# A two-model forward pass on one core: four phases start with two blocks in turn, four seams work in halves and carry 28 extra products

### Which function is being tuned?

```python
        x = x + conv_glu_ffn(rms_norm(x, g_ffn[l]), w_up[l], conv_w[l], conv_b[l], w_down[l])
    return rms_norm(x, g_final)
...
        u = rmsnorm(h, ff1_pre_g[i])
        h = h + 0.5 * rmsnorm(swiglu(u, ff1_w_gate[i], ff1_w_up[i], ff1_w_down[i]), ff1_post_g[i])
        u = rmsnorm(h, mix_pre_g[i])
        z = u @ w_in[i]
...
        h = h + rmsnorm(o @ w_out[i], mix_post_g[i])
        u = rmsnorm(h, ff2_pre_g[i])
        h = h + 0.5 * rmsnorm(swiglu(u, ff2_w_gate[i], ff2_w_up[i], ff2_w_down[i]), ff2_post_g[i])
        gate = jax.nn.sigmoid(rmsnorm(h, ple_pre_g[i]) @ w_ple_gate[i])
        h = h + rmsnorm(gate * (p[i] @ w_ple_proj[i]), ple_post_g[i])
```

### What does the change do?

In the phases up, ff1_up, ff2_up and ple_gate the first two blocks are computed in turn: unit 0 of block 0, unit 0 of block 1, unit 1 of block 0 and so on, so that their 16 units share the sixteen feature chunks as they are prepared; the weights are loaded in that order and their splits stand between the chunks of the prep. Both blocks are collected afterwards, and the late statistic goes to the third block. In the five post norms the last block is collected, added and squared in halves (squares now by ScalarE), the first twelve chunks are folded ahead of it, and TensorE adds five products with the ones for the statistic. The first group of the residual's update is done chunk by chunk. In four seams TensorE multiplies an operand that is long settled with itself, 8 times before and 20 times after the statistic's last products, into a bank that nobody reads. The last weight split of the phase before moves behind the squares on ScalarE and behind the collection on VectorE. Down, ff1_down, ff2_down and their like have no loop any more.

The diff, cut to its core (the rest passes the new arguments and counts through):

```diff
 M_SCORES = [1, 2, 3, 4]
+PAIRED = ["up", "ff1_up", "ff2_up", "ple_gate"]
 STAGE_DST = [0, 12, 16, 4, 20, 21, 25, 29, 33]
 STAGE_END = {7: 0, 20: 1, 33: 2, 47: 3, 49: 4, 57: 5, 65: 6, 73: 7, 83: 8}
...
+                    "ff1_post": (Y[:, 12:16, :], acc_free, PH["in_c"]["c0"]),
+                    "mix_post": (HFc[:, 12:16, :], wo_done, 4),
+                    "ff2_post": (Y[:, 12:16, :], acc_free, PH["ple_gate"]["c0"]),
+                    "ple_post": (HFc[:, 32:36, :], y_done, 4)}[name]
+        def post_bank(name):
+            return 7 if name == "mix_post" else (bank_of(PH[UNDER[name]]["c0"] + 3) + 4) % 8 + 3
 
         def v(name, c=0, n=1):
...
 
+                def first_pair():
+                    for u in range(2 * ph["upc"]):
+                        src = weight(u % 2)[u // 2 * rows:(u // 2 + 1) * rows, bass.ds(col(u % 2, 0), width)]
+                        load(ph["u0"] + u, 0, src.rearrange("(k p) n -> p k n", p=P))
                 def block(c, i):
+                    if name in PAIRED and isinstance(i, int) and c < 2:
+                        if c == 0:
+                            first_pair()
+                        return
...
             colsum = S[:, 1024:1280]
 
+            def keep_busy(name, n):
+                x = T1R[:, 0:2, :] if name == "mix_post" else HR[:, 0, :, :]
+                for _ in range(n):
+                    pe.matmul(acc[:, post_bank(name) - 3, :], x[:, 0, 0:P], x, start=True, stop=True)
+            def post_stat(name):
+                pe.wait_ge(colsum_ready, N[name] + 1)
+                pe.wait_ge(acc_free, PH[UNDER[name]]["c0"] + 3)
+                pe.matmul(acc[:, post_bank(name), 0:T], ones[:, :], colsum, start=True, stop=False)
+                if name != "ple_post":
+                    keep_busy(name, 8)
+                for h in range(2):
+                    pe.wait_ge(post_sq, 2 * POSTS[name] + h + 1)
+                    for k in range(2):
+                        at = 512 * h + T * k
+                        mm = pe.matmul(acc[:, post_bank(name), 0:T], ones[:, :], S[:, at:at + T],
+                                       start=False, stop=h == 1 and k == 1)
+                mm.then_inc(stat_ready, 1)
+                if name != "ple_post":
+                    keep_busy(name, 20)
+                pe.wait_ge(var_ready, N[name] + 1)
...
+                late = 2 if name in PAIRED else 1
                 def block(c, i):
+                    paired = name in PAIRED and isinstance(i, int) and c == 0
+                    if name in PAIRED and isinstance(i, int) and c == 1:
+                        return
                     g = ph["c0"] + c
                     if g == 1:
                         pe.wait_ge(rt_sb, 1)
-                    if g >= 2:
+                    if paired:
+                        pe.wait_ge(acc_free, g)
+                    elif g >= 2:
                         pe.wait_ge(acc_free, i * 2 + (g - 1))
-                    b = bank_of(g)
-                    for u in range(ph["upc"]):
-                        n = ph["u0"] + c * ph["upc"] + u
+                    for v in range(2 * ph["upc"] if paired else ph["upc"]):
+                        b = bank_of(g + v % 2) if paired else bank_of(g)
+                        u = v // 2 if paired else v
+                        n = ph["u0"] + c * ph["upc"] + v
                         s = n % SLOTS
                         ready(u)
...
+            def take_pair(ph, norm):
+                u0 = ph["u0"]
+                split(u0 + 16, 0)
+                split(u0 + 17, 0)
+                take(ph, 0, 0, used=u0 + 15)
+                split(u0 + 18, 0)
+                take(ph, 1, 0)
+                split(u0 + 19, 0)
+                split(u0 + 20, 0)
+                std(norm, bank=stat_bank(ph))
+            def take_halves(ph, name):
+                g = ph["c0"] + 3
+                b = bank_of(g)
+                act.wait_ge(units_used, ph["u0"] + 4 * ph["upc"])
+                act.wait_ge(acc_free, g)
+                act.activation(T1[:, 0:2, :], acc[:, b:b + 2, T:2 * T], ACT.Copy).then_inc(half_t1, 1)
+                act.activation(T1[:, 2:4, :], acc[:, b + 2:b + 4, T:2 * T], ACT.Copy).then_inc(t1_full, 1)
+            def post_squares(name):
+                src, done, count = last_quarter(name)
+                act.wait_ge(colsum_ready, N[name] + 1)
+                for h in range(2):
+                    if h == 0:
+                        act.wait_ge(half_y, POSTS[name] + 1)
+                    else:
+                        act.wait_ge(done, count)
+                    act.activation(S[:, 512 * h:512 * (h + 1)], src[:, 2 * h:2 * h + 2, :].rearrange("p c t -> p (c t)"),
+                                   ACT.Square).then_inc(post_sq, 1)
...
+                    if name in PAIRED and c < 2:
+                        if c == 0:
+                            take_pair(ph, norm)
+                            after(0, 0)
+                            after(1, 0)
+                        return
+                    if post and c == 3:
+                        splits(ph, c, i, 0, ph["upc"] - 1)
+                        take_halves(ph, post)
+                        post_squares(post)
+                        splits(ph, c, i, ph["upc"] - 1)
+                        return
...
+                    elif norm in FIRST_X and c < 3:
+                        act.wait_ge(first_x, 3 * FIRST_X[norm] + c + 1)
+                    elif norm in SRC and (c % 4 == 0 or c == 3 and norm in FIRST_X):
                         act.wait_ge(ssq_src, SRC[norm] + c // 4 + 1)
                     act.activation(dst(c), src(c), ACT.Copy, scale=v(gain, c)).then_inc(xs_hi, 1)
+                    if paired and c >= 5 and c % 2 == 1:
+                        split(ph["u0"] + c - 1, 0)
+                        split(ph["u0"] + c, 0)
                     if sq and c % 4 == 3:
                         square(sq, c // 4)
...
+                if n < 15:
+                    split(ph["u0"] + n + LEAD, 0)
                 if n == 1:
                     std("rec", 1024)
+            post_squares("mix_post")
+            split(ph["u0"] + 15 + LEAD, 0)
             std("mix_post")
...
+            def collect_half(ph, name, h, dst, done):
+                g = ph["c0"] + 3
+                b = bank_of(g) + 2 * h
+                if h == 0:
+                    dve.wait_ge(half_t1, HALF_T1[name])
+                else:
+                    dve.wait_ge(t1_full, t1_count(g))
+                dve.tensor_tensor(dst, acc[:, b:b + 2, 0:T], T1[:, 2 * h:2 * h + 2, :], ALU.add).then_inc(done, 1)
+            def early_fold(name):
+                dve.wait_ge(ssq_done, POOLED[name] + 1)
+                chain(dve.tensor_tensor(S[:, 2048:2560], S[:, 0:512], S[:, 512:1024], ALU.add))
+                dve.tensor_tensor(S[:, 1024:1280], S[:, 2048:2304], S[:, 2304:2560], ALU.add)\
+                   .then_inc(colsum_ready, 1)
...
+            def collect_pair(ph, norm, dst):
+                u0 = ph["u0"]
+                split(u0 + 16, 0)
+                split(u0 + 17, 0)
+                collect(ph, 0, 0, dst[0])
+                split(u0 + 18, 0)
+                collect(ph, 1, 0, dst[1])
+                split(u0 + 19, 0)
+                split(u0 + 20, 0)
+                collected(ph, 1, 0)
+                rstd(norm)
 
...
+                    if halves:
+                        for h in range(2):
+                            t = T2[:, 2 * h:2 * h + 2, :]
+                            if h == 0:
+                                collect_half(ph, halves, h, t, half_c)
+                                dve.wait_ge(half_c, 1)
+                            else:
+                                collect_half(ph, halves, h, t, acc_free)
+                                collected(ph, c, i)
+                            x = X[:, 12 + 2 * h:14 + 2 * h, :]
+                            dve.tensor_tensor(x, x, t, ALU.add).then_inc(ssq_src if h else half_y, 1)
+                        return
                     collect(ph, c, i, T2[:, :, :])
...
+                    if update and c == 0:
+                        update(0, 0)
+                    if update and c < 3:
+                        update(0, c + 1)
+                    elif update and c % 4 == 0:
                         update(c // 4)
...
+                    if paired and c >= 5 and c % 2 == 1:
+                        split(ph["u0"] + c - 1, 0)
+                        split(ph["u0"] + c, 0)
+                if paired:
+                    for g in (1, 2, 3):
+                        add_square(sq, g)
+                    fold(sq)
...
-                def update(g):
+                def update(g, one=None):
+                    if one is not None:
+                        t, x = T2[:, one, :], X[:, one, :]
+                        chain(dve.scalar_tensor_tensor(t, y[:, first + one, :], v(gain, one), RSTD[:, :],
+                                                       ALU.mult, ALU.mult))
```

(140 more changed lines are left out.)

128 lines of the change are left out of this document (70 added, 58 removed).

### What does the profiler show before the change?

The page is one execution under the profiler, slowest core; times in us unless marked ns, Lnnn a source line. Parts: engine busy times, 40 slices in busy tenths (PEclk is TensorE's granted clock), DMA queues, the critical chain, the costliest instruction groups (busy, mean ns, idle before and its releaser), DMA issues.

```text
span 3410.4 us, 51789 instructions
## 1 busy us (share of the span) xinstructions
PE 3243.6 (95%) x19800; PEld 2879.7 (84%) x19800; DVE 2116.0 (62%) x2266; ACT 1575.9 (46%) x1873; POOL 89.3 (3%) x38
## 2 busy tenths in 40 slices
PE   8999999999999997999999998998979999999976
PEld 7989987888888886888888887988968888888865
DVE  5666666666665547555655458655875555554476
ACT  5444455555544334444444344445544444443343
POOL 0000200000000000000000000000100000000001
PEclk9999999999999998999999998999989999999988
DMA  7545554666666664666666664743446665655533
GB/s 248 177 145 150 183 173 144 191 188 186 190 189 187 191 186 135 191 193 189 188 187 189 188 190 138 217 116 105 161 136 187 189 185 184 195 187 191 187 127 103
DMA packets 321856, 595.63 MB, mean 175 GB/s; under 512 B 18276, under 2 KB 41988, under 8 KB 321732
## 3 DMA queue, kind: packets, MB, share of 16 engines
q1 hardware_dynamic: 313856, 587.27, 56.0%
q10 hardware_dynamic: 7876, 6.63, 0.6%
HBM read 591.70 MB, written 2.13 MB: 174 GB/s over the span
## 4 chain that ended last, share of the span: by engine, by line
PE 90%; DVE 5%; ACT 2%; issue 1%; DMA 0%; POOL 0%; POOLq 0%; ACTq 0%; DVEq 0%
PE acc L541 26%; PE acc L543 24%; PE acc L546 23%; PE acc L579 4%; PE acc L582 4%; PE acc L581 4%; ACT wh L989 1%; DVE wl L1419 1%; DVE T L1538 1%; DVE X L1543 0%; ACT OPR L1040 0%; DVE SM L1913 0%; ACT HF L1264 0%; ACT S L1264 0%; DVE RSTD L1497 0%
## 5 line engine op out<-in xcount | busy, mean ns | idle before, releaser
L1419 DVE TENSOR_TENSOR wl<-raw,wh 128x1024 fp32r<-128x1024 f32 x1112 | 1388.4, 1257 | 1114.2 <-ACT wh L989 1112.6
L989 ACT ACTIVATE wh<-raw 128x1024 fp32r<-128x1024 f32 x1112 | 1165.8, 1057 | 1365.2 <-PE acc L546 1084.0
L543 PEld LDWEIGHTS acc<-OPR,wl 128*128 128x128 f32 x4992 | 946.2, 190 | 208.2
L541 PE MATMUL acc<-OPR,wh 128*128 128x512 f32 x2658 | 1049.7, 400 | 46.1 <-DVE OPR L1521 40.4
L543 PE MATMUL acc<-OPR,wl 128*128 128x256 f32 x4992 | 1015.6, 280 | 0.0
L546 PE MATMUL acc<-OPR,wh 128*128 128x512 f32 x2334 | 926.2, 397 | 0.0
L541 PEld LDWEIGHTS acc<-OPR,wh 128*128 128x128 f32 x2658 | 509.9, 192 | 69.8 <-issue 35.5
L543 PEld LDWEIGHTS acc<-HR,wl 128*128 128x128 f32 x2208 | 414.8, 188 | 94.9
L541 PE MATMUL acc<-HR,wh 128*128 128x512 f32 x1138 | 447.0, 396 | 3.5 <-DVE T L1433 2.3
L543 PE MATMUL acc<-HR,wl 128*128 128x256 f32 x2208 | 439.6, 278 | 0.0
L546 PEld LDWEIGHTS acc<-OPR,wh 128*128 128x128 f32 x2334 | 439.4, 188 | 0.0
(11 more groups left out here) (312 smaller groups left out, 1929.9 us busy)
## 6 DMA issues: line engine op xcount, KB each, us to landing
raw<-in_w_up SPq DMA_DIRECT2D x176, 512.0 KB, 4.4
raw<-in_ff_w_gate SPq DMA_DIRECT2D x176, 512.0 KB, 3.7
raw<-in_ff_w_up SPq DMA_DIRECT2D x176, 512.0 KB, 4.4
raw<-in_ff_w_down SPq DMA_DIRECT2D x176, 512.0 KB, 3.8
raw<-in_w_in SPq DMA_DIRECT2D x170, 512.0 KB, 4.1
raw<-in_w_down SPq DMA_DIRECT2D x88, 512.0 KB, 3.7
raw<-in_w_out SPq DMA_DIRECT2D x64, 512.0 KB, 3.7
raw<-in_w_ple_gate SPq DMA_DIRECT2D x32, 512.0 KB, 3.7
```

What stands on the lines that cost most here:

```text
L541: pe.matmul(acc[:, b + t, :], wh[:, s, col:col + P], x, start=first, stop=False)
L543: mm = pe.matmul(acc[:, b + t, 0:T], wl[:, s, col:col + P], x[:, 0, :], start=False, stop=last and t % 2 == 0)
L989: act.activation(wh[:, s, :], raw[:, s, :], ACT.Copy).then_inc(hi_done, 1)
L1419: dve.tensor_tensor(wl[:, s, :], raw[:, s, :], wh[:, s, :].bitcast(F32), ALU.subtract)\
```

### How fast was the old version?

| | before |
|---|---|
| time, median of 3 | 3412.84 us (3411.91 to 3415.19) |
| time of the profiled execution | 3412.71 us |
| its span | 3410.4 us |
| TensorE matmul (PE) busy | 3243.6 us, 95% |
| VectorE (DVE) busy | 2116.0 us, 62% |
| ScalarE (ACT) busy | 1575.9 us, 46% |
| GpSimd (POOL) busy | 89.3 us, 3% |
| DMA queue of the weights | 56.0% of 16 engines |
| chain that ended last: PE / DVE / ACT | 90% / 5% / 2% |
| mean granted clock of TensorE | 0.978 |

### What was expected?

TensorE was taken to bound the kernel except at its seams. Halves 15.5, self-products 4.5 and pairing 18, less 2 us at the end, gave 36 us: 3412.8 to 3376.8, say 3377 us; range 3364 to 3393 us.

### Faster or slower?

New time over old: 0.9871, so faster.

The changed kernel takes 3369.47 us (median of four, 3367.64 to 3370.22) against 3412.38 us (median of four) for the kernel before: a ratio of 0.9871, 95% interval 0.9857 to 0.9885, or 42.9 us less. The profiled execution has a span of 3367.0 us, 43.4 us less than the one before.

A forecast was written before the change was run, and what follows sets the result against it.

The forecast's parts named there:

- the first term: Four seams and the end: halves bring first products sooner by 15.5 us, less 2 us at the end, so 13.5 us.
- the other two: Self-products at 4.5 us over three seams, and two blocks in turn at 18 us behind three seams and in up.
- The seams in halves: Seams: 4 us off each of three and 3.5 us off the second, 15.5 us; early fold costs 2 us at the end.
- The self-products: Seams: if the 28 self-products hold the clock, 1.5 us in each of three, 4.5 us; nothing in the second.
- The pairing: After first products: two blocks in turn save about 2.5, 4, 8.5 us (first, third, fourth seam), 3 us in up; 18 us.
- Up, forecast at 3 us: Start of phase up: two blocks in turn remove 3 us of loss, part of the 18 us.
- VectorE's load: Paired phases: TensorE's 5.6 us per pair of chunks, about 45 us, covers VectorE's preparation and splits of some 38 us.
- The feared way to slower: Four seams: late banks, starved TensorE, delaying self-products cost 10 us each, 3 us at two more places: 3423 us; slower 0.03.

### Why was the prediction right, and where its sizes were off?

The main cause of the 42.9 us is that the first blocks of three phases (ff1_up, ff2_up and ple_gate) no longer starve: their first two blocks run in turn and share each chunk as it is prepared (pairing). With the first two blocks computed one after the other again, the kernel took 3393.0 us instead of 3369.5: 23.5 us, over half of the gain. The rest is the shorter seams, the stretches without products where a post norm stands between two phases, 9.9 us when they are the only change (3402.5 against 3412.4 us), and the self-products, 28 in each seam that keep TensorE busy, 9.5 us without pairing (3402.5 to 3393.0) and 11.1 with it (3380.5 to 3369.5).

The forecast was 36 us, from 13.5, 4.5 and 18 us for these three; put in one after the other they measured 9.9, 9.5 and 23.5 us. That the sum is only 6.9 us off is in part luck: the first term was too large by 3.6 us, the other two too small by 5.0 and 5.5.

- **The seams in halves, forecast at 15.5 us less 2 at the end, so 13.5.** The first product comes 4.26, 4.56, 3.88 and 4.57 us sooner, 17.3 us, and the end is 1.5 us longer, so this part was read well, the 1.28 us table load on the path included. The Trainium skill (ScalarE: Activation LUTs, "What ACT_TABLE_LOAD costs") puts such a load at about 1283 ns; the trace agrees with 1.28 us. What failed is that the gain was counted in full: alone the halves gave 9.9 us. In ple_gate a start 4.6 us earlier was followed by 3.65 us more in the phase. The chunks came as soon after the first product as before. The late statistic, by which the phase's results are normalized, came 2.5 us later after it: TensorE ran the same 64 matmuls in 13.0 us at 0.87 of the clock where it took 11.5 us at full clock, and the load of the input p took 5.8 us instead of 4.7. As this load took 4.2 to 5.8 us in the eight profiles, part of this may be chance.
- **The self-products, forecast at 1.5 us in each of three seams, 4.5 us.** The mechanism was right: with them the clock behind the first seam is 1.00, without them 0.59, and TensorE gets through 21 instead of 13 matmuls in 3.8 us. That the second seam gets nothing was right too: removing its products alone left 3368.7 us. The size was off. Without them the clock stays at its lower level (1.2 of 2.4 GHz) for 3.1, 4.5 and 5.4 us behind the first product of the first, third and fourth seam, of which half is lost, 1.5, 2.3 and 2.7 us. By the stretches between products, those of the first seam give 1.4 to 2.7 us and those of the third and fourth together 5.3 us. The whole term measured 9.5 to 11.1 us. The other 2 to 4 us are not shown to be theirs: with pairing, the profile with them has the first product of up, which lies ahead of every self-product, 2.5 us sooner and the mixer 4.6 us shorter than the one without, by a clock that was at its lower level for less time there. A kernel whose only self-products come after the mixer had it nearly as short, 388.4 us against 387.2 and 391.8. The Trainium skill (TensorE: Matmul & The Clock Gate, "What's actually happening") says that activity releases a throttle between 1.2 and 2.4 GHz. The windows of 4 us behind the fourth seam agree: 0.50 of full without the self-products, 1.00 with them.
- **The pairing, forecast at 18 us.** In the first, third and fourth seam's phases 2.5, 4 and 8.5 us were forecast and 3.9, 6.6 and 13.4 us measured. The forecast came near TensorE's waits alone, which behind the first products of these phases were 3.1, 5.3 and 8.6 us with the blocks one after the other. In ple_gate the clock was 0.90 of full over 50 us besides, which lost another 5 us. That is the larger part of what this term missed.
- **Up, forecast at 3 us, was wrong.** The loss at its start is one wait of 5.76 us for the first chunks, which pairing leaves as it was (5.76 us after too), and slow products behind it. Nothing later was there to win but 0.45 us. Instead the first pair's convolution and gating now stand on VectorE ahead of a weight split, and TensorE waits 1.78 us for it; up and down together are 1.3 us longer by the traces, though the time without pairing there (3368.8 us) is the same within the measurement.
- **VectorE's load.** 16 units fed in turn were forecast to outlast preparation and splits (45 against 38 us). After the first product the changed kernel's ff1_up, ff2_up and ple_gate show no wait for a chunk, as forecast.

Of the 43.4 us between the two profiles, 3.8 lie in in_c, the mixer and wo_r, which the forecast had at nothing. The mixer took 390.4 us before and 387.2 after, and its clock was at the lower level for 23.9 and 17.1 us, which makes 3.4 us; that this comes from the change is not shown.

The feared way to slower, two blocks that free their banks late together and self-products that hold up the next phase, did not come: the bank of the first block came free in time, and in the first seam the last self-product ended 1.39 us before the first real product was ready.

### What carries over to other kernels?

When a phase starts while its input is still being prepared, let two output blocks share each prepared piece: TensorE then has twice the work for each piece, and a wait removed can also save the clock that it would have cost (some 5 us beside 8.6 us of waits in ple_gate; in ff1_up, with 3.1 us of waits, the clock stayed full). Shortening the chain ahead of a phase need not pay in full: first products that came 16.7 us sooner in four seams were worth 9.9 us, as a longer end and a slower phase behind one seam took the rest. Before adding pairing at a place, look whether its loss is one wait for the first piece, which pairing cannot touch, or several behind it.

### What did the runs show of the hardware that was not expected?

Self-products do not always hold the clock. In the changed kernel's third seam it fell to 0.57 over the 4 us behind the first product, after a wait of only 1.87 us, while in the two kernels that lack only earlier seams' products (the second's, or the first's and second's) no window there was below full and ff2_up with ff2_down took 736.6 us instead of 738.2.

Stretches that no edit touches differ by a few microseconds between profiles, and the granted clock accounts for most of it. The first product of up came at 542.7 to 547.8 us. In these two profiles the clock was at its lower level for 10.2 and 20.5 us of the first 540, and half of the difference is 5.1 us. In the six others it was there for 13.7 us each, and that product still came between 543.8 and 545.8 us. The mixer took 387.0 to 388.4 us in the five profiles with at least some self-products and 390.4 to 391.8 in the three without, even where the only ones kept come after it. Windows of the kernel without self-products and of the one with the late ones only, each with the whole mixer and then the same 80 us inside it:

```profile
2085.70:2477.50 391.80, 369.91 (x2829) 353.41 (x2830) 273.00 (x411) 199.10 (x310) 18.73 (x7) 0.97 0.48 153
2215.00:2295.00 80.00, 73.05 (x514) 67.56 (x513) 47.09 (x105) 35.73 (x85) 0.00 (x0) 0.94 0.35 109
```

```profile
2083.50:2471.90 388.40, 366.75 (x2830) 350.32 (x2831) 273.20 (x411) 199.20 (x310) 18.74 (x7) 0.97 0.51 154
2212.80:2292.80 80.00, 73.06 (x539) 67.62 (x538) 49.78 (x114) 36.09 (x88) 0.00 (x0) 0.98 0.38 110
```

The work is the same to one matmul. Over the whole mixer the rounded clock does not tell them apart; over the 80 us it does, 0.94 with 514 matmuls against 0.98 with 539. Added up over the mixer, the clock was at its lower level for 27.3 us in the first and 20.5 us in the second, and half of the difference is the 3.4 us. In all eight profiles the mixer less half of its time at the lower level is 377.7 to 378.7 us.

What lets the clock fall more often there stays open. The second kernel's self-products come only after the mixer, so within the profiled execution they cannot be the cause; another effect of the changed program, or chance between executions, is not told apart by one profile of each kernel. The Trainium skill (TensorE: Matmul & The Clock Gate, "What's actually happening") calls the number of slow products at a kernel's start variable from run to run. What these runs show is that the time at the lower clock differs between profiles, at the start and in the mixer.
